# Narrow chunks as one product, scaled weights transposed, rope angles later, and an expert seam that overlaps

## What was changed

- `ik`, `ak` and `ckv` become chunks of 128 columns, each one product group of 24. The index chunk now carries `ik`, `kr` and 32 columns from `iw` on; the A chunk carries `ak` and `av`. `iwt` and `avt` are new units of two transposes that bring the index weights and the A values to tokens on partitions. The second copy of the keys (partitions 64 to 127) comes by a small DMA inside SBUF.
- Softmax weights: before, TensorE multiplied `prob` by a diagonal matrix of the reciprocals. Now VectorE scales `prob` in place (branch D also combines its two maps there), and TensorE transposes.
- The rope angles are computed after the unit `ik`, and `keep_busy` ahead of layer 0's first chunk falls from 6 to 3.
- Experts: the FEW expert's last turn and down units of a pair are moved into the first group of the next pair; `scatter` of the last pair moves behind that group's `a1` of FEW, with the output copies and additions of ScalarE and VectorE. The loops over pairs are unrolled.

```diff
-PRE = ["params", "stats1", "lam", "iq", "ik", "cq", "ckv", "@I0", "sq", "@I1", "sk", "@I2", "mla_stats"]
+PRE = ["params", "stats1", "lam", "iq", "ik", "cq", "iwt", "ckv", "@I0", "sq", "@I1", "sk", "@I2", "mla_stats"]
...
+FILL[4].append("avt")
...
-            return {"ik": 132, "ak": 192, "ckv": 192}.get(c, COLS)
+            return 128 if c in ("ik", "ak", "ckv") else COLS
...
-                                        keep_busy((6, 14)[l])
+                                        keep_busy((3, 14)[l])
...
+                narrow = [((0, 256), "feat", (0, 128), 0)]
                 PARTS = {
-                    "ik": [((0, 256), "feat", (0, 128), 0), ((256, 260), "tok", (128, 132), 0),
-                           ((260, 264), "tok", (128, 132), 1)],
-                    "ak": [((0, 256), "feat", (0, 128), 0), ((256, 320), "tok", (128, 192), 0),
-                           ((320, 384), "tok", (128, 192), 1)],
-                    "ckv": [((0, 256), "feat", (0, 128), 0), ((256, 512), "feat", (64, 192), 0)],
+                    "ik": narrow, "ak": narrow, "ckv": narrow,
...
+                    elif name == "avt":
...
+                        for t in range(TB):
+                            ins = pe.transpose(acc[:, t * 64:(t + 1) * 64], ckvT[64:128, t * 128:(t + 1) * 128],
+                                               C["ident"][64:128, 64:128])
...
-                    for n, m in enumerate(maps):
+                    for n in range(len(maps) // per):
                         for j in range(kb):
...
-                            ins = mm(tp[:, o:o + 128], prob[:, t % 2, n * keys + j * 128:n * keys + (j + 1) * 128],
-                                     diag[:, t % 2, n * 128:(n + 1) * 128], start=(n == 0 and j == 0),
-                                     stop=(n % per == per - 1), skip_group_check=True)
+                            o, at = n * keys + j * 128, n * per * keys + j * 128
+                            ins = pe.transpose(tp[:, o:o + 128], prob[:, t % 2, at:at + 128], C["ident"])
...
-                        act.copy(akT[:], acc[:, 0:256])
-                        read_out(act.copy(avt[:].rearrange("p t d -> p (t d)"), acc[:, 256:384]), name)
+                        step(act.copy(akT[0:64, :], acc[0:64, 0:256]))
+                        read_out(act.copy(ckvT[64:128, :], acc[64:128, 0:256]), name)
+                        act.dma_start(akT[64:128, :], akT[0:64, :]).then_inc(key_doubled, 16)
...
+                        p4 = pr.rearrange("p (a two k) -> p a two k", two=2, k=keys)
+                        for a in range(n // 2):
+                            ins = TS(p4[:, a, 1, :], p4[:, a, 1, :], rec[:, 2 * a + 1:2 * a + 2], None, ALU.mult)
+                        step(ins)
+                        for a in range(n // 2):
+                            ins = STT(p4[:, a, 0, :], p4[:, a, 0, :], rec[:, 2 * a:2 * a + 1], p4[:, a, 1, :],
+                                      ALU.mult, ALU.add)
...
+                        p3 = pr.rearrange("p (n k) -> p n k", n=n)
+                        TT(p3, p3, rec.unsqueeze(2).broadcast_to([P, n, keys]), ALU.mult).then_inc(weights_ready, 1)
...
+                        if name == "ik" and l < 1:
+                            rope_angles()
...
+        for pair in range(PAIRS):
+            for g in range(EG):
+                trail = (pair, g - 1) if g >= 1 else (pair - 1, EG - 1)
+                EUNITS += [(pair, BIG, g, "a0"), (pair, BIG, g, "a1"), (pair, BIG, g, "b0")]
+                if trail[0] >= 0:
+                    EUNITS.append((trail[0], FEW, trail[1], "d0"))
+                EUNITS.append((pair, BIG, g, "b1"))
+                if trail[0] >= 0:
+                    EUNITS.append((trail[0], FEW, trail[1], "d1"))
+                EUNITS += [(pair, FEW, g, "a0"), (pair, FEW, g, "a1"), (pair, FEW, g, "b0"),
+                           (pair, BIG, g, "d0"), (pair, FEW, g, "b1"), (pair, BIG, g, "d1")]
...
+                        up(FEW, g, "a1")
+                        if g == 0 and pair >= 1:
+                            scatter(it - 1, 2 * pair)
                         up(FEW, g, "b0")
```

More of the change, by code:

```diff
@@ L434, in sources @@
                 return [(0, w_out[l, :, :, i:i + COLS])]
-            if c in ("ak", "ik"):
-                i = COL[c]
-                return [(0, w_in[l, :, :, i:i + 64]), (64, w_in[l, :, :, i:i + width(c) - 64])]
+            if c == "ik":
+                return [(at, w_in[l, :, :, COL[n]:COL[n] + w]) for at, n, w in ((0, "ik", 64), (64, "kr", 32),
+                                                                                (96, "iw", 32))]
             return [(0, w_in[l, :, :, COL[c]:COL[c] + width(c)])]
@@ L535, in trunk @@
         e_hi = sem("e_hi")
-        e_full = [sem(f"e_full{i}") for i in range(3)]
+        e_full = [sem(f"e_full{i}") for i in range(ELO)]
         e_used = [sem(f"e_used{i}") for i in range(ELO)]
@@ L557, in trunk @@
         UP = ("a0", "a1", "b0", "b1")
+        PAIRS = EXPERTS // 2
+        G2 = 2 * EG
         EUNITS = []
[L559 to L566, removed]
@@ L569, in trunk @@
+        EUNITS += [(PAIRS - 1, FEW, EG - 1, "d0"), (PAIRS - 1, FEW, EG - 1, "d1")]
         NEU = len(EUNITS)
[L570 to L573, removed]
         def raw_at(r):
             return raw[:, r, :] if r < RAW else raw_more[:, r - RAW, :]
[L579 to L586, removed]
@@ L588, in wait_unit_used, with e_unit, wait_used @@
-        def wait_unit_used(eng, it, kind, g, part):
[L590 to L597, removed]
+        def e_unit(it, kind, g, part):
+            return it // PAIRS * NEU + EUNITS.index((it % PAIRS, kind, g, part))
+        def wait_used(eng, n):
+            eng.wait_ge(e_used[n % ELO], n // ELO + 1 + BEGUN)
@@ L598, in load_pair, with load_units @@
+        def wait_unit_used(eng, it, kind, g, part):
+            wait_used(eng, e_unit(it, kind, g, part))
+        def load_units(sp, p, place):
+            experts = {}
+            for j, (pair, kind, g, part) in enumerate(EUNITS):
+                n = p * NEU + j
+                r = n % ERAW
+                if n == RAW:
                     sp.wait_ge(m_split, 4 * L)
-                if very_first and j == 4:
+                if n == 4:
                     sp.wait_ge(mixer_over, 3 * L)
@@ L602, in load_pair @@
                     sp.wait_ge(npass_ready, 1)
[L603 to L609, removed]
+                if n >= ERAW:
+                    sp.wait_ge(e_full[(n - ERAW) % ELO], (n - ERAW) // ELO + 1)
+                if (pair, kind) not in experts:
+                    if p == 0 and pair == 0 and kind == BIG:
+                        experts[pair, kind] = 0
+                    else:
+                        experts[pair, kind] = place((2 * pair - 2) % EXPERTS + kind)
+                e, half = experts[pair, kind], int(part[1])
                 if part[0] == "d":
@@ L694, in place @@
             def place(n):
[L696 to L700, removed]
+                return sp.value_load(order_i[0:1, n:n + 1], min_val=0, max_val=EXPERTS - 1)
+            load_units(sp, 0, place)
             npass = sp.value_load(npass_i[0:1, 0:1], min_val=1, max_val=2)
             with sp.If(npass > 1):
-                load_pair(sp, place(EXPERTS - 2), place(EXPERTS - 1), PAIRS)
-                with sp.Fori(0, PAIRS - 1) as pair2:
-                    load_pair(sp, place(2 * pair2), place(2 * pair2 + 1), pair2 + PAIRS + 1)
+                load_units(sp, 1, place)
             for b in range(2):
@@ L870, in unit @@
                         mm(acc[:, 0:2], C["ones"][0:32, :], small[0:32, 0:2], start=True, stop=True).then_inc(acc_full, 1)
+                    elif name == "iwt":
+                        acc = wait_acc_free(pe, name, l)
+                        carry(pe)
+                        wait_drained(pe, "ik", l)
+                        carry(pe)
+                        for t in range(TB):
+                            ins = pe.transpose(acc[:, t * 32:(t + 1) * 32], krr[96:128, t * 128:(t + 1) * 128],
+                                               C["ident"][96:128, 96:128])
+                        ins.then_inc(acc_full, 1)
+                    elif name == "avt":
+                        acc = wait_acc_free(pe, name, l)
+                        carry(pe)
+                        wait_drained(pe, "ak", l)
+                        carry(pe)
+                        for t in range(TB):
+                            ins = pe.transpose(acc[:, t * 64:(t + 1) * 64], ckvT[64:128, t * 128:(t + 1) * 128],
+                                               C["ident"][64:128, 64:128])
+                        ins.then_inc(acc_full, 1)
                     elif name == "mla_stats":
@@ L1305, in one_pair @@
                         up(BIG, g, "b1")
-                        if g >= 1:
-                            down(FEW, g - 1, "d1")
-                        else:
[L1309 to L1317, removed]
+                        if follows:
```

(161 more changed lines are left out.)

179 lines of the change are left out of this document (42 added, 137 removed).

## The computation

```python
def _hybrid_mixer(h, ...):
    (aq, ak, av, iq, ik, iw, cq, ckv, kr, sq, sk, sv, dq, dk, dv, gates) = _split_cols(h @ w_in)
    # widths: 256 64 64 256 64 4 256 128 32 256 256 256 256 256 256 4096
    ya = _dsa(...)             # softmax over the 64 keys that relu(iq.ik)*iw picks, one key head ak, av
    yb = _mla(...)             # latents cq, ckv; rotary key kr
    yc = _stick_breaking(...)
    yd = _diff_attn(...)       # attn = p[:, :, 0] - lam * p[:, :, 1]
    g = sigmoid(gates)
    merged = sum(g[:, :, n] * (y @ w_branch[n]) for n, y in enumerate((ya, yb, yc, yd)))
    return merged @ w_out

def _rope_angles(positions):
    ang = positions[..., None] * inv
    return cos(ang), sin(ang)

def _moe(h, router_w, router_b, w1, w3, w2):
    top_val, top_idx = lax.top_k(tok @ router_w + router_b, 2)
    for e in range(8):         # w1, w3: 1024 x 3584; w2: 3584 x 1024
        out = out + combine[:, e:e + 1] * ((silu(tok @ w1[e]) * (tok @ w3[e])) @ w2[e])

def reference(x, c, ...):
    for l in range(2):
        x = x + g1 * _hybrid_mixer(rmsnorm(x) * (1 + sc1) + sh1, ...)
        x = x + g2 * (_swiglu if l == 0 else _moe)(rmsnorm(x) * (1 + sc2) + sh2, ...)
    return _rmsnorm(x, final_norm_g)
```

## Where the time went without the edit

| What | Value |
|---|---|
| profiled execution, its time / its span | 1845.21 us / 1843.4 us |
| PE, DVE, ACT, POOL busy | 95%, 83%, 62%, 27% |
| chain that ended last: PE, DVE, DMA, issue | 65%, 15%, 12%, 4% |
| mean granted TensorE clock | 0.978 |
| L1033, the weights' turn (x192 in the two layers) | median 275 ns each |
| L1969, the diagonal, 180 to 360 us, 128x256 / 128x512 | 1274 ns / 806 ns |
| 80 to 100 us: PE, DVE busy | 17.16, 19.82 us |
| experts, 1185 to 1330 us: PE busy, GB/s | 141.02 of 145 us, 397 |

### Its profile

How to read it: one execution, slowest core, us unless ns; L and a number is a source line. 1 busy time by engine, 2 the same in 40 slices (tenths; PEclk the granted TensorE clock), 3 DMA queues, 4 the chain that set the end, 5 groups by cost and what they waited for, 6 DMA issues and landing times.

```text
span 1843.4 us, 26830 instructions
## 1 busy us (share of the span) xinstructions
PE 1757.7 (95%) x10482; PEld 1527.7 (83%) x10482; DVE 1524.0 (83%) x1294; ACT 1140.1 (62%) x1148; POOL 504.7 (27%) x367
## 2 busy tenths in 40 slices
PE   5989999999999999999899999999999999999997
PEld 5978898899999889898688777887788877888775
DVE  6878885798976557857789988999989999899996
ACT  3464443344433654434578887788877888788874
POOL 0786871188887307832000000000000000000000
PEclk7999998999998999999999999999999999999999
DMA  9655563467766535542599999999999999999993
GB/s 319 206 162 163 183 213 114 160 216 253 254 208 198 168 110 162 175 171 93 202 381 396 398 398 392 352 397 397 397 385 344 397 398 396 394 355 396 397 397 119
DMA packets 252382, 516.92 MB, mean 280 GB/s; under 512 B 16019, under 2 KB 102877, under 8 KB 237917
## 3 DMA queue, kind: packets, MB, share of 16 engines
q1 hardware_dynamic: 240582, 473.18, 70.3%
q0 software_dynamic: 11520, 41.95, 6.4%
q10 hardware_dynamic: 150, 0.04, 0.0%
HBM read 514.09 MB, written 1.05 MB: 279 GB/s over the span
## 4 chain that ended last, share of the span: by engine, by line
PE 65%; DVE 15%; DMA 12%; issue 4%; ACT 3%; SPq 1%; POOL 0%; DVEq 0%; ACTq 0%
PE ps L728 45%; DMA raw_more<-in_moe_w 7%; DVE elo L2170 6%; DMA raw<-in_moe_w 4%; DVE slo L412 3%; PE ps L720 3%; PE ps L721 3%; PE ps L1004 2%; PE ps L1210 2%; PE ps L1033 1%; PE ps L734 1%; ACT ehi L1632 1%; PE ps L1192 1%; PE ps L1063 1%; PE ps L797 1%
## 5 line engine op out<-in xcount | busy, mean ns | idle before, releaser
L2170 DVE TENSOR_TENSOR elo<-raw_more,ehi 128x2048 fp32r<-128x2048 f32 x192 | 432.1, 2284 | 5.7 <-ACT ehi L1632 4.8
L412 DVE TENSOR_TENSOR slo<-raw,shi 128x1024 fp32r<-128x1024 f32 (+2 forms) x210 | 380.2, 1852 | 64.6 <-ACT shi L403 64.1
L1632 ACT CAST ehi<-raw_more 128x2048 fp32r<-128x2048 f32 x192 | 365.7, 1914 | 61.1 <-DMA raw_more<-in_moe_w 48.0
L728 PE MATMUL ps<-hh,shi 128*128 128x256 f32 x1280 | 369.5, 289 | 8.8 <-DVE slo L412 6.0
L728 PE MATMUL ps<-hl,shi 128*128 128x256 f32 x1280 | 361.5, 282 | 0.0
L728 PE MATMUL ps<-hh,slo 128*128 128x256 f32 x1280 | 361.2, 282 | 0.0
L2170 DVE TENSOR_TENSOR elo<-raw,ehi 128x2048 fp32r<-128x2048 f32 x144 | 324.7, 2284 | 3.4 <-ACT ehi L1632 2.3
L1632 ACT CAST ehi<-raw 128x2048 fp32r<-128x2048 f32 x144 | 274.0, 1909 | 51.3 <-DMA raw<-in_moe_w 33.7
L403 ACT CAST shi<-raw 128x1024 fp32r<-128x1024 f32 (+2 forms) x210 | 208.7, 1031 | 111.8 <-PE ps L728 97.3
L728 PEld LDWEIGHTS ps<-hh,shi 128*128 128x128 f32 x1280 | 244.5, 191 | 19.7 <-issue 12.9
L728 PEld LDWEIGHTS ps<-hl,shi 128*128 128x128 f32 x1280 | 244.6, 191 | 0.4
(11 more groups left out here) (338 smaller groups left out, 3068.0 us busy)
## 6 DMA issues: line engine op xcount, KB each, us to landing
raw_more<-in_moe_w SPq DMA_DIRECT2D x192, 1024.0 KB, 12.6
raw<-in_moe_w SPq DMA_DIRECT2D x144, 1024.0 KB, 12.8
raw<-in_w_in SPq DMA_DIRECT2D x50, 1024.0 KB, 5.2
ada_raw<-in_ada_w POOLq DMA_DIRECT2D x80, 512.0 KB, 4.7
raw<-in_ffn_w SPq DMA_DIRECT2D x33, 1024.0 KB, 5.4
raw<-in_w_branch SPq DMA_DIRECT2D x8, 1024.0 KB, 4.9
raw<-in_w_out SPq DMA_DIRECT2D x8, 1024.0 KB, 5.0
raw<-in_ada_w SPq DMA_DIRECT2D x4, 1024.0 KB, 9.8
```

The source lines that it names most:

```text
L412: dve.tensor_tensor(slo[:, u, 0:n], raw[:, slot, half * n:(half + 1) * n], shi[:, u, 0:n].bitcast(f32), ALU.subtract).then_inc(split_full[ ...
L728: ins = mm(outp, lhs, rhs, start=first and n == 0, stop=last and n == 2, skip_group_check=True)
L1632: act.copy(ehi[:, j % EHI, :], raw_at(j % ERAW)).then_inc(e_hi, 1)
L2170: TT(elo[:, j % ELO, :], raw_at(j % ERAW), ehi[:, j % EHI, :].bitcast(f32), ALU.subtract) \
```

## On the chip

Faster: a run takes 1.1% less time than it did.

The changed kernel takes 1825.12 us (median of 4 runs, 1819.3 to 1828.87) against 1846.82 (1841.83 to 1852.74) for the kernel before: a ratio of 0.9892, with a 95% interval of 0.9864 to 0.992. That is about 20 us less, where 37 were forecast, and just above the forecast range. The profiled execution took 1828.87 us (span 1826.9), the slowest of the four.

What follows compares the result with a forecast made beforehand. The prediction took TensorE as the limit for most of the time in both mixers, with DMA and TensorE nearly balanced in the experts. It summed 10 + 9 + 13 - 3 + 2 + 6 = 37 us to 1810 us, range 1797 to 1824.

Steps and rivals of the forecast that it cites:

- the weights' turn: Attention in both mixers: transposing scaled weights instead of diagonal products saves 13 us on TensorE, less 3 us for VectorE.
- The 13 us: TensorE's saving in the mixers: four blocks turn in 0.47 us as transposes, 0.89 as products; branch D needs only two.
- 3 us for VectorE: Attention in both mixers: taken back from the turn's gain because VectorE multiplies up to 512 columns in place of 256.
- The narrow chunks: Early and A-key chunks of both mixers: narrow products cost nearly as much as wide; 10 us plus 9 us gained.
- The early chunks: Index-key and latent chunks: only 9 of 16 us counted, because VectorE's index selection and splits end last soon after.
- The rope angles: Straight ahead of the first split: they leave the chain and land where VectorE is tight, 2 us gained.
- The expert seam: Three seams of the experts: filling the waits of the tail gives about 2 us at each, 6 in all.
- The rival: Whole kernel: VectorE ends last everywhere, through weight multiply, branch D steps and seam copies; 1858 us, chance of slower 0.02.

## Afterwards

### Why the prediction was wrong: the clock, and VectorE in part, took the weights' turn back

**The main cause.** The new turn of the softmax weights (VectorE scales them, TensorE transposes them) was forecast to give 10 us: 13 on TensorE, 3 back on VectorE. In the full kernel it gave none. On the narrow chunks and the new seam, with the angles in their old place, the kernel took 1824.6 us with scaled weights and transposes and 1821.1 with the diagonal products, on one chip, and the two ratios to the kernel before are 0.9866 and 0.9868. An earlier timing of the same two kernels had 1823.9 and 1820.4 us. With this turn alone on the kernel before, it gave 6.7 us (ratio 0.9964, interval 0.994 to 0.9987). The step that failed is the price of the other products: they were left at the clock that they had beside the diagonal products, with no term for a lower one.

The 13 us themselves are there. A turn of four blocks takes 0.44 to 0.50 us as transposes and 0.89 to 1.00 as products, and one of branch D 0.22 to 0.28. Yet over the whole run TensorE was busy for 1727.3 us with the scaled weights and 1723.2 with the diagonal: what it saved in the turns came back in its other products. The table takes the stretches from 180 to 360 and from 680 to 860 us together. Clock time lost is (1 - mean granted clock) x length, an upper bound by estimate, since a low clock costs nothing where TensorE waits. The last column is the mean granted clock of the whole run, as the median over the executions of that kernel that were timed beside each other.

| Kernel | clock time lost, us | TensorE idle, us | granted clock, whole run |
|---|---|---|---|
| chunks and seam, diagonal | 7 | 13 | 0.979 |
| the same, scaled weights and transposes | 25 | 16 | 0.971 |
| the same, transposes without the scaling | 16 | 13 | 0.972 |
| kernel before | 11 | 10 | 0.976 |
| kernel before, scaled weights and transposes | 16 | 16 | 0.974 |

- **A term that was missing: the clock.** From 180 to 260 and from 680 to 760 us the mean granted clock was 0.94 to 0.96 in each of the five profiles of kernels with the transposes, and 0.98 to 1.00 in each of the six with the diagonal. Leaving the scaling out altogether, so that TensorE was busy for 79.00 and 79.36 us and hardly waited, left it at 0.96 and 0.94; that kernel took 1819.5 us, only 1.7 below the one with the diagonal. So VectorE's scaling is not what keeps the forecast gain away. The clock is at its lower level, 1.2 GHz, for parts of the stretch: one chunk of 48 products that began there and ended at 2.4 GHz (mean granted clock 0.67) takes 8.36 us, where 5.85 is usual at 2.4 GHz. By the table the clock takes up to 9 us of the 13 without the scaling, and up to 18 with it. The Trainium skill (TensorE: Matmul & The Clock Gate, PE-mode transpose) says, beside a bf16 measurement, that the full clock does not engage for transpose-mode work; these windows agree with it, and the low level outlasts the transposes into the chunk behind them. That the transposes themselves bring the drop, and not the shorter work between chunks, was not separated further, and no run held the clock up to show the time that it takes.
- **A mis-sized term: 3 us for VectorE.** The scaling kept VectorE busy for 43 us in the run where the diagonal took 24. It touches 512 columns where the diagonal often had 256, and branch D needs a second dependent step; in the changed kernel one such step of two instructions (L1970) takes 2.89 us on the chain. From 180 to 260 us VectorE was busy for 78.01 of 80 us with the scaling and 67.62 with the diagonal; from 680 to 760, 73.92 against 67.01. What counts is how long TensorE waits for it: 3 us more by the table, 4 to 6 in the two other pairs of profiles. The forecast had the path price nearly right, though not the work behind it. Taking the scaling out gave 5.1 us by the medians and nothing by the ratios.

Why the turn pays alone and not on top of the chunks is in part open. The whole-run clock fell by 0.002 alone and by 0.006 to 0.008 on top, which goes the same way as the times. That the chunks use up VectorE's slack is not seen: in the two 180 us stretches together it was busy for 266 us before and 269 with the chunks alone.

**The narrow chunks (forecast 19 us: 10 in the A-key chunks, 9 in the early ones): right in the sum.** Alone, with fewer warming products, they gave 16 us (ratio 0.9913, 0.9872 to 0.9955). In layer 1 the A-key chunk with a gate half went from 120 products in 13.84 us to 72 in 8.62, 5.2 us less. The early chunks were forecast to be about half lost, because VectorE's index selection and splits end last soon after them. In layer 0 they were lost wholly: the reciprocal behind the index work starts at 90.54 us before and at 90.25 with the chunks alone, and from 80 to 100 us VectorE is 19.82 busy of 20 in both. In layer 1 the stretch from the first of these chunks to that reciprocal fell from 48.0 to 41.3 us. The warming products went from 6 to 3 in every one of these kernels, so their effect was not separated; in the profile of the chunks alone the first full chunk took 8.00 us at a mean granted clock of 0.71.

**The rope angles (forecast 2 us gained): no gain, and by the trace a small loss.** Ahead of the first split the nine instructions took 3.5 us. After the index-key chunk they take from 56.36 to 65.2, 8.8 us, with GpSimd at work: one that took 0.42 us takes 2.53. TensorE is busy for 3.42 us of these 8.8. The Trainium skill (SBUF — State Buffer, Who interferes with whom) says that the port pair shared by VectorE and GpSimd is an exclusive lock, and that an instruction of VectorE with two SBUF inputs contends with one of GpSimd that reads SBUF; the durations agree. The slow one has two such inputs and ends at 62.98 us, just after a multiply of GpSimd that ran from 60.78 to 62.68; two of the same kind just ahead of it, beside no such multiply, took 0.42 us each. The first chunk starts 3.5 us earlier, but the reciprocal behind the index work starts 1.8 us later (92.28 against 90.44 us with scaled weights, and 1.7 later in the pair with the diagonal). In time, the kernel with late angles took 1.1 us more on one chip (1821.5 against 1820.4, both with the diagonal); the changed kernel stands at 0.9892 against 0.9866 and 0.9874 for the same kernel with early angles, 3 to 5 us. The intervals overlap, so the times alone do not settle the sign.

**The expert seam (forecast 6 us): right in kind, too small.** Alone it gave 10 us (ratio 0.9944). The stretch from the router's products to the square root of the final norm took 940 to 944 us in the three profiles with the old seam, and 930 to 933 in the eight with the new one. DMA kept 396 GB/s through the seam instead of 359. The prediction took 2 us for each of three seams; it was about 3.

Sum by the ratios: chunks 16, seam 10, turn 0, angles 0 to -5, so 21 to 26 us less; measured 20. The rival, that VectorE ends last everywhere and makes the kernel slower, came true in a small part: VectorE's share of the chain rose from 15 to 20%, and TensorE was idle for 4 us of 80 in the two attention windows where it had been idle for less than 1, but the chunks and the seam carry the kernel.

### What to carry to other kernels

Work that moves from a nearly full engine to the next fullest must be costed at the rate that engine shows in that same stretch, with its neighbours at work; what it costs in time is the wait that it causes, which was far less here than the busy time it added. When products are replaced by transposes, price the whole stretch at the granted clock that it will have, not at the one it had: 13 us saved in the turns went for nothing. Taking products out need not bring this: without the 48 narrow products of a chunk the clock stayed at 1.00 and 0.98 in the same windows. For a seam in which a full buffer stops a nearly saturated DMA, the bytes missed there bound the gain: by estimate, from 359, 346 and 367 GB/s over 46, 49 and 46 us against 397, they were worth 14 us here, and 10 came back. This part of the gain did not depend on the others.

### What the runs showed of the hardware

- The granted clock of a stretch fell with transposes although TensorE stayed 99% busy: 0.96 and 0.94 against 1.00 and 1.00 with products of the same blocks. Over whole runs on that chip the median was 0.971 and 0.972 (with and without the scaling) against 0.979.
- The granted clock in layer 0 differs between runs of the same code: 0.97 and 0.84 from 100 to 160 us in two kernels with identical mixers. The kernel before spread over 1837 to 1856 us, more than most parts of this change are worth.
- A 32x256 instruction of VectorE went from 0.42 to 2.53 us beside a multiply of GpSimd, six times its length.
